# Hybrid encoder step: the stick-breaking value products in one visit per step, and half of the output weights split on GpSimd

## What was changed

Two things are changed in steps 20 to 39.

1. For steps 20 to 38, TensorE does the values of all five groups in one visit, in slice 0 of the next iteration, after that iteration's first two `turn`s. `aT` grows from 4 to 7 groups for that; `pad` shrinks by as much. ScalarE's `output` of such a step moves from slice 0 to slice 1 of that iteration, behind the two `collect`s there.
2. GpSimd makes both parts of the first 8 pieces of the output weights, after its masks, as soon as each has landed; VectorE still does the other 8, and waits once for GpSimd's first 8.

```diff
-    RAW, RING, ZS, AT, LAG, POS = 6, 4, 4, 4, 2, 5
+    RAW, RING, ZS, AT, LAG, POS = 6, 4, 4, 7, 2, 5
...
+    def gathered(x):
+        return SB0 <= x < NSTEP - 1
+    values_at = {}
+    for x in range(NSTEP):
+        for g in range(len(groups(x))):
+            if gathered(x):
+                values_at.setdefault((x + 1, 0), []).append(grp0[x] + g)
+            else:
+                y, j = owner[grp0[x] + g + LAG] if grp0[x] + g + LAG < len(owner) else (NSTEP, grp0[x] + g + LAG - len(owner))
+                values_at.setdefault((y, [j in slots for slots in SLICES].index(True)), []).append(grp0[x] + g)
...
-        pad = sbuf("pad", [P, 1792])
+        pad = sbuf("pad", [P, 256])
...  GpSimd:
+            def split_w_out(n):
+                k, j = divmod(n, 2)
+                e = raw_of["wout", n]
+                part = (slice(None), slice(j * BANK, (j + 1) * BANK))
+                piece = raw[:, slot_of(e)].rearrange("p a b -> p (a b)")
+                pool.wait_ge(raw_loaded[slot_of(e)], raw_landed[e])
+                nc.gpsimd.tensor_copy(t["wo_hi"][k][part], piece).then_inc(wo_hi_done, 1)
+                pool.wait_ge(wo_hi_done, n + 1)
+                nc.gpsimd.tensor_tensor(t["wo_lo"][k][part], piece, t["wo_hi"][k][part].bitcast(F32),
+                                        ALU.subtract).then_inc(wo_lo_done, 1)
             make_masks()
+            for n in range(EARLY):
+                split_w_out(n)
...  ScalarE:
-                    if 0 <= i - 1 and s == 0:
+                    if 0 <= i - 1 and s == (1 if gathered(i - 1) else 0):
                         output(i - 1)
...  VectorE:
                 if n == EARLY:
+                    dve.wait_ge(wo_lo_done, EARLY)
                     dve.wait_ge(scored, seg0[SPU * (NU - 1)])
...
-                for n in wout_at.get(i, ()):
+                late = [n for n in wout_at.get(i, ()) if n >= EARLY]
+                for n in late:
                     split_w_out(n)
-                for n in wout_at.get(i, ()):
+                for n in late:
                     low_w_out(n)
...  TensorE:
-                    for j in turned_now:
-                        if grp0[i] + j >= LAG:
-                            values(grp0[i] + j - LAG)
-                    for j in slots:
-                        if i == NSTEP and j < LAG:
-                            values(len(owner) - LAG + j)
+                    for G in values_at.get((i, s), ()):
+                        values(G)
```

## The computation

```python
def _stick_breaking(q, k, v, q_pos, k_pos):
    z = jnp.einsum('bqhd,bkhd->bhqk', q, k) * (SB_HEAD_DIM ** -0.5)
    causal = k_pos[None, :] < q_pos[:, None]
    log_keep = jnp.where(causal, jax.nn.log_sigmoid(-z), 0.0)
    after = lax.cumsum(log_keep, axis=3, reverse=True) - log_keep
    a = jnp.where(causal, jnp.exp(jax.nn.log_sigmoid(z) + after), 0.0)
    o = jnp.einsum('bhqk,bkhd->bqhd', a, v)
...
mixed = concat([diff_attention, stick_breaking])          # 1024 wide
h = x + mixed @ w_out
y = rms_norm(h + swiglu(rms_norm(h)))
```

## Baseline

| | |
|---|---|
| runs | 1407.98 us median of 3 (1407.74 to 1408.68) |
| profiled execution, first to last instruction | 1402.7 us; no other time of it is listed, and the runs' median is 5.3 us above it |
| TensorE busy | 1360.7 us, 97% |
| VectorE, ScalarE, GpSimd busy | 1001.4, 624.0 and 453.8 us |
| stick-breaking steps 20 to 39 | about 429.7 to 575.3 us of the span |

### Profiler output for the unedited kernel

One profiled execution on the slowest core, in us unless ns is written; L12 is line 12 of the kernel. 1 busy time (PEld: TensorE's weight loads), 2 busy tenths in 40 slices (PEclk: granted clock), 3 DMA queues, 4 the chain that ended last, 5 costly groups with the idle time before them and its releaser, 6 DMA issues.

```text
span 1402.7 us, 23799 instructions
## 1 busy us (share of the span) xinstructions
PE 1360.7 (97%) x9152; PEld 1193.2 (85%) x9152; DVE 1001.4 (71%) x1317; ACT 624.0 (44%) x1112; POOL 453.8 (32%) x416
## 2 busy tenths in 40 slices
PE   7999999989999999999799999999999999999997
PEld 5778888768888777788689999999999998788886
DVE  6896858698868999766686776665766666754466
ACT  7634333288887887333442132232132232533343
POOL 2133331200010000111274454454454454644343
PEclk9999999999999999999999999999999999999999
DMA  7265542464444454433134443444442448854554
GB/s 256 71 213 191 203 158 74 146 185 135 126 128 122 143 140 137 150 136 107 53 121 155 164 157 110 144 145 155 166 155 109 147 171 290 293 180 165 164 181 172
DMA packets 172200, 218.05 MB, mean 155 GB/s; under 512 B 19836, under 2 KB 110328, under 8 KB 170680
## 3 DMA queue, kind: packets, MB, share of 16 engines
q1 hardware_dynamic: 163416, 193.13, 42.3%
q0 software_dynamic: 3840, 12.58, 2.9%
q10 hardware_dynamic: 4832, 10.82, 2.1%
HBM read 152.98 MB, written 63.50 MB: 154 GB/s over the span
## 4 chain that ended last, share of the span: by engine, by line
PE 47%; DMA 1%; DVE 1%; issue 1%; SPq 0%; ACT 0%; POOL 0%; ACTq 0%; DVEq 0%
PE ps_feed L2985 11%; PE ps_feed L2986 11%; PE ps_feed L2987 11%; PE ps_feed L3016 4%; PE ps_feed L3015 4%; PE ps_feed L3014 4%; PE ps_feed L3030 1%; PE ps_feed L3031 1%; DMA aux<-in_w_down 0%; DMA s_dram<-blocks 0%; DVE parts_early L2853 0%; SPq L2558 0%; DVE blocks L2832 0%; DVE blocks L2831 0%; SPq L2540 0%
## 5 line engine op out<-in xcount | busy, mean ns | idle before, releaser
L792 PE MATMUL ps_proj<-shared 128*128 128x512 f32 x224 | 90.1, 402 | 2.2 <-DVE shared L546 1.3
L2666 ACT COPY aux<-ps_feed 128x544 f32<-128x544 f32 x22 | 13.5, 615 | 170.3 <-PE ps_feed L2987 170.3
L794 PE MATMUL ps_proj<-shared 128*128 128x512 f32 x224 | 88.1, 393 | 0.0
L793 PE MATMUL ps_proj<-shared 128*128 128x512 f32 x224 | 88.0, 393 | 0.0
L2616 POOL TENSOR_TENSOR ring_more<-staging,ring_more 128x512 fp32r<-128x512 f32 x45 | 69.5, 1549 | 56.5 <-ACT ring_more L2652 56.4
L2616 POOL TENSOR_TENSOR shared<-staging,shared 128x512 fp32r<-128x512 f32 x41 | 60.0, 1467 | 83.4 <-ACT shared L2652 83.4
L1431 ACT COPY aT<-ps_aT 128x512 f32<-128x512 f32 (+2 forms) x168 | 81.1, 525 | 9.8 <-PE ps_aT L1760 8.9
L1760 PE MATMUL ps_aT<-ident,z 128*128 128x128 f32 (+1 forms) x568 | 83.2, 279 | 1.9 <-DVE z L1603 1.7
L2880 DVE TENSOR_TENSOR blocks<-ps_feed,blocks 128x512 f32<-128x512 f32 x56 | 36.0, 682 | 66.1 <-PE ps_feed L3016 66.1
L1603 DVE TENSOR_TENSOR_SCAN z<-z,near 128x1024 f32<-128x1024 f32 (+7 forms) x64 | 81.4, 1335 | 0.0
L2985 PE MATMUL ps_feed<-shared,ring_more 128*128 128x272 f32 x264 | 76.6, 290 | 2.0 <-issue 2.0
(11 more groups left out here) (372 smaller groups left out, 4524.4 us busy)
## 6 DMA issues: line engine op xcount, KB each, us to landing
staging<-s_dram SPq DMA_DIRECT2D x50, 256.0 KB, 4.4
staging<-in_w_gate SPq DMA_DIRECT2D x11, 1024.0 KB, 7.8
blocks<-in_w_up SPq DMA_DIRECT2D x11, 1024.0 KB, 5.4
blocks<-in_w_down SPq DMA_DIRECT2D x11, 1024.0 KB, 9.7
t_dram<-blocks SPq DMA_DIRECT2D x11, 1024.0 KB, 3.9
s_dram<-blocks SPq DMA_DIRECT2D x11, 1024.0 KB, 5.2
w_raw<-in_w_in SPq DMA_DIRECT2D x10, 1024.0 KB, 6.9
staging<-in_cache_sb_v POOLq DMA_DIRECT2D x31, 256.0 KB, 3.1
```

The source lines that it names most:

```text
L792: nc.tensor.matmul(res, a_hi[:, k, cols], b_hi[:, k], start=start, stop=False)
L793: nc.tensor.matmul(res, a_hi[:, k, cols], b_lo[:, k], start=False, stop=False)
L794: return nc.tensor.matmul(res, a_lo[:, k, cols], b_hi[:, k], start=False, stop=(k == HK - 1))
```

## Expected

TensorE binds, with a loop through ScalarE's last copy close behind, which gathering makes the bound. Thirteen steps at 0.6 give +7.8, the ends +1.5: 1408.0 + 9.3 = 1417.3 us, range 1409 to 1426.

## Timing with the edit

Slower: a run takes 0.73% more time than it did.

The kernel after takes 1417.53 us, the median of five runs (1416.62 to 1420.58); the kernel before 1407.74 (five runs, 1406.14 to 1408.68). The ratio is 1.0073, with a 95% interval of 1.0062 to 1.0084: slower by 9.8 us. The profiled execution of after has a span of 1415.7 us and took 1417.53.

A forecast was written before the change was run, and what follows sets the result against it.

The forecast's parts named there:

- What bounds the kernel: Steps 29 to 33: TensorE busy without a gap, and a loop through ScalarE's last copy with little room.
- one stretched head: Step 29's first eight transposes take 1.28 us against 0.97 in step 30, the second four waiting for ScalarE's last copy.
- What TensorE saves: Two of three values visits go, 0.30 us, plus 0.15 in slice 2: 0.45 us per step, 0.50 at most.
- The loop: Step 30, between ScalarE's last copies: 3.84 us head plus 4.58 of ScalarE's list, 8.42 us against 7.24 before.
- Where TensorE stands: TensorE was to stand before its second `turn` for some 1.6 us per step.
- How the terms add: Per step 0.6 us: 1.31 of values and 0.5 of `output` enter the loop, less ScalarE's waits and the room.
- the room: Slack in the loop through ScalarE's last copy before the change, taken as little at its head.
- The ends: Step 20 gives back 0.4 us, steps 34 to 39 cost 1.9 more: +1.5 us in all.
- VectorE and GpSimd: Splitting 8 pieces on GpSimd takes 8.8 us off VectorE; nothing taken for it, up to 8 us kept for the range.
- The hold of 1.0 us: A VectorE subtraction with both inputs in SBUF takes 1.68 us beside GpSimd's subtraction in `feed`, against 0.69 beside idle GpSimd.
- That rival: GpSimd holds scans that `turn` waits for, up to 8 x 1.0 us on top: 1418 to 1426; chance 0.07.
- The base: Span 1402.7 becomes 1412.0; the runs' median lies 5.3 above the span, so 1408.0 + 9.3 = 1417.3 us.

The follow-up runs named there:

- e1_out0: The kernel after with ScalarE's `output` back in slice 0, values still gathered in one visit; 1411.59 us, 1.0033 of before.
- e3_gather: The kernel after without GpSimd's split: values gathered and `output` moved, VectorE splits all 16 pieces; 1416.59 us, 1.0070 of before.
- e7_before_copy4: The kernel before with only ScalarE's copy of the last group moved ahead of slice 1's `keep` and piece; 1408.43 us, 1.0005 of before.
- e8_piece_first: e5_both with slice 1's piece made ahead of slice 1's `keep` on ScalarE; 1406.37 us, 0.9992 of before.
- e10_out1: The kernel before with only `output` of steps 20 to 38 moved from slice 0 to slice 1; 1408.26 us, 1.0004 of before.
- e4_pool: The kernel before with only its first 8 pieces split on GpSimd; 1406.89 us, 1.0003 of before.
- e5_both: The kernel after with `output` back in slice 0 and the last group's copy ahead of slice 1's `keep` and piece; 1411.30 us, 1.0025 of before.
- e2_copy4: The kernel after with ScalarE's copy of the last group ahead of slice 1's `keep` and piece, behind `output`; 1411.99 us, 1.0036 of before.
- e6_both_dve: e5_both with all 16 pieces split by VectorE and none by GpSimd; 1407.57 us, 1.0001 of before.

## Review

### Why the prediction was right

It forecast 1417.3 us and the five runs have 1417.53; the mechanism it named is the one that e1_out0 and e3_gather show. By its steps:

- *What bounds the kernel.* Right: TensorE, with a loop through ScalarE's last copy close behind, which was read from one stretched head; e7_before_copy4 removed the stretch by taking that copy earlier. The waits view of before did not show it, since TensorE is counted busy between its matmuls.
- *What TensorE saves.* 0.43 us per step, 0.45 taken: from 514.52 to 516.64 the one visit takes 2.12 instead of 0.80 + 1.03 + 0.59, and slice 2's two transposes 0.24 (0.22 taken) instead of 0.37. The 2.11 taken for the visit was a slip, 1.03 + 10 x 0.11 is 2.13, and made no difference. TensorE's own step, 6.8 us, agrees with e8_piece_first's 7.23 less its wait of 0.40. By the Trainium skill, TensorEngine Tiling (Array Packing), Key Properties, a change of the tiling mode drains TensorE. The trace goes with that: the same 36 matmuls take 0.30 us less in one visit than in three. The saving was real, but off the path.
- *The loop.* Step 30: 0.14 for the handover, 0.56 for the transposes, 2.12, and 1.05 to the first `keep`, 3.87 against 3.84; ScalarE's list 522.30 - 517.69 = 4.61 against 4.58. The loops of steps 30, 31, 32, 33 and 29 are 8.48, 8.44, 8.28, 8.06 and 8.20 by the starts of the values visits; 8.42, 8.41, 8.29, 8.03 and 8.15 were added up. Thirteen of them cost +8.3 us (taken +7.8).
- *Where TensorE stands.* Partly off: 1.6 us before its second `turn` were forecast, and it is 1.2 there (1.06 idle in step 30) and 0.40 before slice 2's. It made no difference to the sum, since ScalarE sets the pace, but in step 30 it is the wait that keeps e8_piece_first from TensorE's saving.
- *How the terms add.* The sum was right, and the sentence that explained it (1.31 of values, 0.5 of `output`, less the room) was too: e10_out1 shows that `output` is free until the values have used the room, and e1_out0 that it costs 5.8 us once they have. The room itself was read too small: by the same readings e10_out1 was expected to lose 0.1 to 0.5 us per step, and it lost nothing.
- *The ends.* Step 20 gives back 0.6 (0.4 taken); the loops of 34 to 38 are 7.69, 7.90, 7.90, 5.18 and 5.23 (7.6, 7.9, 7.9, 5.1, 5.1), and the tail costs +2.2 (taken +1.9). The sum is +9.9, against +9.3.
- *VectorE and GpSimd.* Nothing for either was right in this order. The sizes were off: GpSimd's copy took 0.74 us on the mean (1.0 taken) and its subtraction 1.63 (1.47), and VectorE was busy for 34.20 us of the unit, where 34.6 to 39.4 were added up. The hold of 1.0 us from the earlier trace rows is a mean over eleven subtractions of which one, 0.68 us, ran beside an idle GpSimd; the ten others took 1.78 to 1.79, and what a hold costs depends on when VectorE's operation starts (last section). TensorE's waits for scans are 0.9 us in all. That rival fell by e4_pool and e3_gather; in e5_both, where ScalarE's loop is shorter, the holds do bind.
- *The base.* That the runs' median lies 5.3 us above the span was true of that one profile, not of the kernel: a run of after takes 1.8 us more than its own span, and before's profiled execution was a short one. The forecast of the span, 1412.0, is therefore 3.7 us under the 1415.7 measured; the forecast of the time added its difference to the median, so this did not enter it.

### What to carry to other kernels

A two-buffer ring makes a loop out of two engines' lists; add up that loop, from one release to the next, before gathering work, because small visits between the producer's turns are also the time in which the consumer empties the ring. Look for stretched runs (the same instructions with a longer time to the next start), since a wait inside a pipelined run can be missing both from the idle time and from the waits. And the order of the slower list is worth as much as its length: here `output`, one copy and one piece moved on ScalarE gave back 11 us of a kernel whose saved switches then brought at most one.

### What the hardware showed beside

GpSimd and VectorE hold each other up in both directions, and the one that starts later waits. A VectorE operation with both inputs in SBUF that starts inside a GpSimd operation ends later by what is left of that one, less 0.1 us: in e2_copy4 the scan of 128x896 that started 0.90 us before the end of GpSimd's subtraction took 2.79 instead of 2.01, the low part of 128x384 that started 1.25 before such an end 1.66 instead of 0.55, and in after a scan of 128x1024 that started 1.22 before it 3.36 instead of 2.28. Low parts with an input in PSUM did not grow (`kT_lo`, 0.68 to 0.69 us beside GpSimd and alone). The other way round, GpSimd's subtraction, 1.27 alone, took 3.15 when a scan had 2.1 us left at its start, and its copy, 0.61 alone, took 1.03 behind a VectorE subtraction. GpSimd's timeline of after:

```profile
506.10 1.03 POOL L1381 CAST shared<-staging 128x512 fp32r<-128x512 f32 x1 [16.41 <-DMA staging<-in_w_out]
507.21 3.15 POOL L1383 TENSOR_TENSOR shared<-staging,shared 128x512 fp32r<-128x512 f32 x1
...
529.08 0.61 POOL L1381 CAST shared<-staging 128x512 fp32r<-128x512 f32 x1 [4.95 <-DMA staging<-in_w_out]
529.77 1.27 POOL L1383 TENSOR_TENSOR shared<-staging,shared 128x512 fp32r<-128x512 f32 x1
```

Handing work to an idle GpSimd is therefore not free for a VectorE that is near the path: in e5_both against e6_both_dve it cost 3.7 us net. In after, where ScalarE's loop sets the pace, the same holds cost nothing (e3_gather).
